# Hybrid SSD and gated-DeltaNet block on 8 cores: four narrow weight units are moved from the SSD stages into four of the heads

## The chip, the cores and the metric

The kernel runs on the 8 cores of one Trainium2 chip. Every core computes 32 of the 256 output tokens; all cores run the same program and exchange nothing. The metric is the device time in microseconds of the slowest core.

## The reference, cut to what matters

The input h has 272 tokens (16 learned ones and 256 given) of 2048 features. All is float32.

```python
proj = rmsnorm(h) @ w_in              # z, xbc, dt, qkv, gate, a, b, merge_logits
y_ssd = group_rmsnorm(SSD(conv(xbc), dt) * silu(z))     # 4 groups of 8 heads of 64
y_gdn = rmsnorm(GDN(conv(qkv), a, b)) * silu(gate)      # 16 heads of 128
m = sigmoid(gate_ssd) * (y_ssd @ w_branch_ssd) + sigmoid(gate_gdn) * (y_gdn @ w_branch_gdn)
h = h + m @ w_out
q = rmsnorm(h) @ w_query              # scores against product keys, best 16 experts of 8 heads
out = rmsnorm(h + experts(rmsnorm(h), q))
```

GDN is a chunked gated delta rule that goes from chunk to chunk over all tokens, so every core needs k and v of all 272 tokens; z, gate, the merge logits, the branch, output and query products are needed only for a core's own 32 tokens.

## The kernel before, in words

**Units and quarters.** All weights pass once through the core in one stream, in the order in which TensorE (PE) uses them. The stream is made of *units*. A *wide* unit (k, v, B, x) is a block of 128 output features for all 272 tokens; it has 4 *quarters*. A *narrow* unit (q, C, gate, z, mix_gdn, mix_ssd, branch_gdn, branch_ssd, out, query) is a block of 512 output features for the own tokens (64 columns of tokens for q and C, 32 for the others); it has 16 quarters. There are 804 quarters, 212 wide and 592 narrow. A wide quarter has four items (L428, 16 matmul records), a narrow one is a single item (L476, 8 records). Two quarters are one transfer of 512 KB, 402 in all.

**The ring.** SyncE issues the transfers (L407) into a ring of 16 slots. Transfer i waits until the two quarters of transfer i - 16 are done on PE (L406), then PE waits for the landing before it uses the first of its quarters. So SyncE is never more than 16 transfers ahead of PE.

**The written order.** `weave` merges wide and narrow quarters by a plan of letters: W is a wide quarter, 1 is a quarter of a W (one item), N a narrow quarter. Every string of a plan is what PE does at one step (`fill(n)`) between two steps of the serial chain of a head (GDN) or of an SSD group, whose matmuls wait for VectorE (DVE) and ScalarE (ACT). A head is one stage with the plan `G_PLAN`: 8 W (k and v of the next head) and 16 N in four clusters `NNNN` at steps 7, 11, 14 and 17. The last head has `G_PLAN_LAST` (20 W, 16 N). Then come three SSD stages with `S_PLANS` of 20 W and 16, 48 and 32 N, of groups 0, 1 and 2 (the W of a stage are B and x of the next group), and a fourth stage, of group 3, with 32 N and no W. After it everything is narrow: branch_ssd, out and query, 64 quarters each. Quarter 580 is the first of the fourth stage.

**A narrow unit's way out.** ACT copies its sums out of its PSUM bank (`take_out`, L839), PE transposes them back into the bank (`turn`, L502), DVE copies the result out (`take_in`, L1095) and raises `narrow_in`. PE turns a unit two quarters after its end (`TURN_LAG`). The next unit in the same bank waits for `narrow_in` of the unit before. All narrow units up to quarter 580 share bank 1.

**Steps of the SSD stages that the prediction speaks of.** PE: transposes of x and the C times B product (L699) after ACT's Silu of B and x (L1006, L1007), which needs the last x unit's copy (L833) and its four convolution taps on DVE (L1183, L1178); in group 0 a sum over squares (L709), which needs ACT's square (L1018), and ACT comes to that only when it has copied out the x unit of the same `fill(1)`; the product with the weights of the chunk (L724); the first branch_gdn unit, which needs the normalised and gated o_all (DVE, L1433 to L1439). In a head: L631 is the last matmul step before cluster 14.

**The end.** Behind the stream the 32 token columns' experts are gathered by indirect DMAs (GpSimd) and applied (DVE L1637, PE L799 and L806).

Of the kernel before, what the change touches and what calls it, by code (L numbers as in the profile page):

```python
# [32 lines left out]
GDN_HEADS, DK = 16, 128  # L33
# [16 lines left out]
QUARTERS = []  # L50


def unit(kind, n):
    UNITS.append((kind, n))
    return [(len(UNITS) - 1, part) for part in range(4 if kind in WIDE else KT)]
# [14 lines left out]
def weave(plan, wide, narrow):  # L70

    letters = "".join(plan).replace("1" * QT, "W")
    assert letters.count("W") == len(wide) and letters.count("N") == len(narrow) and "1" not in letters, plan
    wide, narrow = iter(wide), iter(narrow)
    QUARTERS.extend(next(wide if letter == "W" else narrow) for letter in letters)
# [2 lines left out]

G_PLAN = ("", "", "1111", "111", "111", "111", "111", "NNNN", "11", "1", "1", "NNNN", "11", "11", "NNNN", "11", "11",
          "NNNN", "11", "11", "")  # L80
G_PLAN_LAST = ("W", "W", "W", "W", "NNNN", "W", "W", "W", "W", "NNNN", "W", "W", "WW", "W", "NNNN", "W", "W", "WW",
               "W", "NNNN", "WW")
S_PLANS = (
    (),
    ("WWWW", "WWWWNNNN", "WWWWNNNN", "WWWW", "WWWW", "NNNN", "NNNN", ""),
    ("WWWWNNNNNNNN", "WWWWNNNNNNNN", "WWWWNNNNNNNN", "WWWWNNNNNNNN", "WWWW", "NNNNNNNN", "NNNNNNNN", ""),
    ("WWWWNNNNNNNN", "WWWWNNNNNNNN", "WWWWNNNNNNNN", "WWWW", "WWWW", "NNNNNNNN", "", ""),
    ("NNNN", "NNNN", "NNNN", "NNNN", "", "", "", ""))


K_TAPS_AT = (9, 10, 11, 12)
# [6 lines left out]
weave(("W" * 8,), unit("k", 0) + unit("v", 0), [])  # L98
G_STARTS, S_STARTS = [], []

for _h in range(GDN_HEADS - 1):
    _j, _i = divmod(_h, 4)
    _kind, _n = (("gate", _j), ("mix_gdn", _j), ("q", _j + 1) if _j < 3 else ("C", 0), ("mix_ssd", _j))[_i]
    G_STARTS.append(len(QUARTERS))
    weave(G_PLAN, unit("k", _h + 1) + unit("v", _h + 1), unit(_kind, _n))

_narrow = {1: (("z", 1),), 2: (("z", 2), ("branch_gdn", 0), ("branch_gdn", 1)), 3: (("z", 3), ("branch_gdn", 2)),
           4: (("mix_ssd", 3), ("branch_gdn", 3))}
for _g in range(SSD_GROUPS):
    (S_STARTS if _g else G_STARTS).append(len(QUARTERS))  # L110
    _wide = unit("B", _g)
    for _b in range(XB):
        _wide += unit("x", XB * _g + _b)
    weave(S_PLANS[_g] if _g else G_PLAN_LAST, _wide, sum((unit(*u) for u in _narrow[_g]), []) if _g else unit("z", 0))
S_STARTS.append(len(QUARTERS))
# [5 lines left out]
N_QUARTERS = len(QUARTERS)  # L121
UNIT_NO = {u: i for i, u in enumerate(UNITS)}
IS_WIDE = [kind in WIDE for kind, _ in UNITS]
ENDS = [max(q for q, (u, _) in enumerate(QUARTERS) if u == i) + 1 for i in range(len(UNITS))]
# [10 lines left out]
BANK = [2 * (COUNT[u] % 2) if IS_WIDE[u] else LAST_UNITS.index(u) % 2 if u in LAST_UNITS else 1 for u in range(len(UNITS))]  # L135
# [3 lines left out]
TURN_LAG = 2  # L139
TURN_AT = {}  # L140
for _u in range(len(UNITS)):
    if not IS_WIDE[_u]:
        _last = UNITS[_u] in (("out", 3), ("query", 3))
        TURN_AT[ENDS[_u] - 1 + (0 if _last else TURN_LAG)] = _u
WIDTH = {kind: BACK if kind in ("q", "C") else OWN for kind, _ in UNITS}

WIDES = {q for q in range(N_QUARTERS) if IS_WIDE[QUARTERS[q][0]]}


ITEMS = [sum(QT if q in WIDES else 1 for q in range(p)) for p in range(N_QUARTERS + 1)]  # L150


def g_plan(h):

    return G_PLAN if h < GDN_HEADS - 1 else G_PLAN_LAST


def g_end(h, n):

    return G_STARTS[h] + quarters_of(g_plan(h)[:n + 1])  # L160
# [25 lines left out]
def build(nc, xT_d, w_d, down_d, up_d, const_d, w_fin_d, out_d):  # L186
    ctx = ExitStack()
    with ctx:
# [231 lines left out]
        def _(pe):  # L420
# [91 lines left out]
            def mixer_g(h):  # L512

                def fill(n):
                    items(ITEMS[G_STARTS[h]] + items_of(g_plan(h)[:n + 1]))
                    if h + 1 < GDN_HEADS and n == G_SUMS_AT:
                        norm_sums(h + 1)
# [1322 lines left out]
```

How the kernel before makes its waits and increments, by code:

```python
        @block.sync  # L396
        def _(sp):
            for part in range(4):
                ks = slice(part * QT, (part + 1) * QT)
                sp.dma_start(xT[:, ks, :], xT_d[:, ks, :]).then_inc(X_IN[part], 16)
            sp.dma_start(const[:, :], const_d).then_inc(K["const_in"], 16)
            for half in range(N_QUARTERS // 2):
                if half >= RING:
                    for q in (2 * (half - RING), 2 * (half - RING) + 1):
                        sp.wait_ge(K["quarter_done"], q + 1)
                sp.dma_start(ring[:, half % RING, :], w_d[half]).then_inc(W_IN[half % RING], 16)
            sp.wait_ge(K["quarter_done"], Q_AT)
            for b in range(4):
                sp.dma_start(w_fin[b * OWN:(b + 1) * OWN, :], w_fin_d[0:1, b * 512:(b + 1) * 512].partition_broadcast(OWN)) \
                    .then_inc(K["fin_in"], 16)
            sp.wait_ge(K["out_done"], 1)
            for b in range(2):
                sp.dma_start(out_d[:, b * 512:(b + 1) * 512], out_sb[b * OWN:(b + 1) * OWN, :]).then_inc(K["out_in"], 16)
            sp.wait_ge(K["out_in"], 64)
# [21 lines left out]
            def wide_k(q, k):  # L438
                u, part = QUARTERS[q]
                kind, n = UNITS[u]
                half, out = q // 2, PA[BANK[u]]
                if k == 0:
                    if part == 0 and BEFORE[u] is not None:
                        pe.wait_ge(K["wide_in"], COUNT[BEFORE[u]])
                    if kind == "rates":
                        pe.wait_ge(K["normed"], part + 1)
```

## Time and profile before

| what | value |
|---|---|
| time before, median of 3 runs | 1095.96 us (1095.76 to 1097.87) |
| profiled execution: time | 1096.26 us |
| profiled execution: span of the slowest core (core 2) | 1094.4 us (all cores: 1087.0 to 1094.4) |
| PE busy | 930.7 us, 85% |
| PE weight load busy | 612.7 us, 56% |
| DVE busy | 463.4 us, 42% |
| ACT busy | 276.9 us, 25% |
| GpSimd busy | 159.1 us, 15% |
| stream transfers: count, size, median time to landing | 402, 512 KB, 7.8 us |
| mean granted TensorE clock, core 2 | 0.848 |

The span goes from the first to the last instruction of a core; the profiled execution's own time is 1.9 us longer. The granted clock is a share of 2.4 GHz: 1.00 is 2.4 GHz, 0.50 is 1.2 GHz. The page's slices of 27.4 us show the shape: PE is at nine tenths and more from slice 1 to slice 26, then at six or seven tenths; the DMA engines are at six to eight tenths in the heads and at nine and more from the middle of the SSD stages to the end.

```
PE   1889999999999999999999999986676647766665
PEclk9999999999999999999999999996556665555555
DMA  9978777887788887778676799999999989999996
```

### The profile page before, as it was taken

Reading aid. Unit: us, or ns where it says so; the run is one execution under the profiler, and the core shown is the slowest. Engines: PE = TensorE matmul, PEld = TensorE weight load, DVE = VectorE, ACT = ScalarE, POOL = GpSimd, SP = SyncE. Lnnn points to the kernel's source line nnn. Section 1 sums busy time; section 2 is a strip of 40 time slices with the busy share of each in tenths; the row PEclk is TensorE's granted clock in tenths of the full one; section 3 lists DMA queues with packets and bytes.
Section 4 is the critical chain, followed back from the end, with each engine's and each line's share of the span. In section 5 each row is a group of like instructions: output and inputs, shape, how many; then the busy total and the mean of one; then the engine's idle time right before and its main releaser. Section 6 shows DMA issues by size and latency. Waiting matters only on the chain.

```text
span 1094.4 us, 28263 instructions; the slowest of 8 cores (1087.0 to 1094.4 us)
## 1 busy us (share of the span) xinstructions
PE 930.7 (85%) x12337; PEld 612.7 (56%) x12337; DVE 463.4 (42%) x1196; ACT 276.9 (25%) x660; POOL 159.1 (15%) x234
## 2 busy tenths in 40 slices
PE   1889999999999999999999999986676647766665
PEld 0557777777777777777666767673345432222221
DVE  5255545554555555555433422230001445534432
ACT  5334334333333333333113202040000101100001
POOL 0021211112222221110100000000000033332310
PEclk9999999999999999999999999996556665555555
DMA  9978777887788778887676799999999989999996
GB/s 290 337 136 230 232 218 207 224 218 209 209 227 232 212 217 227 225 238 211 176 203 173 225 301 318 340 287 343 321 326 338 323 261 340 343 340 333 340 342 235
DMA packets 69658, 287.53 MB, mean 263 GB/s; under 512 B 7968, under 2 KB 8032, under 8 KB 61216
## 3 DMA queue, kind: packets, MB, share of 16 engines
q1 hardware_dynamic: 58896, 214.46, 63.7%
q0 software_dynamic: 10464, 71.05, 21.9%
q8 instruction: 97, 1.59, 0.6%
q14 instruction: 25, 0.20, 0.1%
q10 hardware_dynamic: 176, 0.23, 0.1%
HBM read 285.34 MB, written 0.36 MB: 261 GB/s over the span
## 4 chain that ended last, share of the span: by engine, by line
PE 64%; DMA 28%; DVE 4%; issue 3%; ACT 2%; SPq 0%; POOL 0%; POOLq 0%; ACTq 0%; DVEq 0%
PE ps_low L428 20%; PE ps_high L428 20%; DMA ring<-w_stream 12%; DMA ring<-up,arena 12%; PE ps_low L476 10%; PE ps_high L435 4%; DMA arena<-down,arena 2%; PE ps_low L435 1%; DMA arena<-const 1%; PE ps_high L799 1%; PE ps_low L806 1%; PE ps_low L576 1%; DVE arena L1340 1%; PE ps_low L502 1%; PE ps_low L583 1%
## 5 line engine op out<-in xcount | busy, mean ns | idle before, releaser
L476 PE MATMUL ps_low<-ring,arena 128*32 128x128 f32 (+1 forms) x4416 | 212.8, 320 | 46.4 <-DMA ring<-w_stream 42.5
L428 PE MATMUL ps_high<-arena,ring 128*64 128x272 f32 x1728 | 232.7, 397 | 5.3 <-DVE arena L1130 5.3
L428 PE MATMUL ps_low<-arena,ring 128*64 128x272 f32 x1664 | 213.4, 400 | 0.0
L476 PEld LDWEIGHTS ps_low<-ring,arena 128*32 128x32 f32 (+1 forms) x4416 | 142.7, 124 | 101.6 <-DMA ring<-w_stream 61.5
L428 PEld LDWEIGHTS ps_high<-arena,ring 128*64 128x64 f32 x1728 | 126.5, 138 | 49.8 <-DVE arena L1130 6.1
L428 PEld LDWEIGHTS ps_low<-arena,ring 128*64 128x64 f32 x1664 | 119.7, 139 | 55.3 <-issue 6.7
L1637 DVE SCALAR_TENSOR_TENSOR arena<-arena,ps_high 128x2048 f32<-128x2048 f32 x32 | 73.2, 2288 | 98.8 <-PE ps_high L799 98.8
L806 PE MATMUL ps_low<-ring,arena 128*32 128x512 f32 x256 | 61.9, 1058 | 52.3 <-DMA ring<-up,arena 49.7
L1715 POOL DMA_INDIRECT arena<-down,arena x32 | 30.2, 942 | 440.8 <-DVE arena L1598 354.0
L1178 DVE SCALAR_TENSOR_TENSOR arena<-arena 128x272 f32<-128x272 f32 (+1 forms) x216 | 90.3, 445 | 3.8
L799 PE MATMUL ps_high<-hf_hl,token_of 64*128 64x512 f32 x128 | 66.3, 667 | 8.6 <-DVE arena L1637 8.5
L799 PEld LDWEIGHTS ps_high<-hf_hl,token_of 64*128 64x128 f32 x128 | 36.9, 318 | 65.2 <-issue 34.9
L435 PEld LDWEIGHTS ps_high<-arena 128*64 128x64 f32 x1472 | 62.9, 138 | 18.3 <-issue 5.8
L1095 DVE COPY arena<-ps_low 128x128 f32<-128x128 f32 x32 | 9.3, 292 | 150.5 <-PE ps_low L502 150.3
L435 PE MATMUL ps_high<-arena 128*64 128x64 f32 x1472 | 69.0, 222 | 0.6 <-DVE arena L1314 0.6
L1655 POOL DMA_DIRECT2D arena<-gcs_scratch x16 | 9.3, 580 | 332.7 <-PE ps_high L658 210.5
L806 PEld LDWEIGHTS ps_low<-ring,arena 128*32 128x32 f32 x256 | 7.2, 139 | 76.2 <-issue 60.8
L839 ACT COPY arena<-ps_low 128x128 f32<-128x128 f32 (+1 forms) x37 | 10.0, 270 | 148.7 <-PE ps_low L476 148.7
L1067 ACT ACTIVATE arena<-arena 128x1 f32<-128x1 f32 x32 | 6.5, 203 | 156.8 <-DVE arena L1637 156.8
L1183 DVE TENSOR_SCALAR arena<-arena 128x272 f32<-128x272 f32 (+1 forms) x24 | 9.1, 395 | 83.3 <-ACT arena L833 83.3
L428 PE MATMUL ps_low<-arena 128*64 128x128 f32 (+2 forms) x496 | 35.6, 256 | 4.5 <-DVE arena L1237 4.5
L1233 DVE RECIPROCAL arena<-arena 128x101 f32<-128x101 f32 (+1 forms) x48 | 37.3, 781 | 3.6 <-ACT arena L919 3.0
(265 smaller groups left out, 1011.1 us busy)
## 6 DMA issues: line engine op xcount, KB each, us to landing
ring<-w_stream SPq DMA_DIRECT2D x402, 512.0 KB, 7.8
arena<-gcs_scratch POOLq DMA_DIRECT2D x16, 192.0 KB, 8.4
arena<-xT SPq DMA_DIRECT2D x4, 544.0 KB, 7.6
arena<-const SPq DMA_DIRECT2D x1, 1024.0 KB, 14.6
arena<-gcs_scratch POOLq DMA_DIRECT2D x1, 512.0 KB, 17.4
arena<-down,arena POOLq DMA_INDIRECT x32, 32.3
ring<-up,arena POOLq DMA_INDIRECT x32, 34.0
arena<-xT POOLq DMA_DIRECT2D x1, 256.0 KB, 10.5
```

Source lines behind the costliest of these rows:

```text
L428: last = mm(out[g, :], lhsT[:, g], rhs, start=start, stop=stop)
L435: last = mm(out[g, :], lhsT, rhs, start=True, stop=True)
L476: last = mm(out[j * width:(j + 1) * width, 0:cols], tokens, ring[:, half % RING, at:at + cols], start=(part == 0), stop=(part == KT - 1))
L502: last = tr(out[:, i * P:(i + 1) * P], sums[:, i * P:(i + 1) * P], ident)
L576: last = tr(m[1][:, c * Q:(c + 1) * Q], vkq[:, c * Q:(c + 1) * Q], ident)
L583: last = mm(m[0][g, at_half(c)], T[:, c, :], ident[:, g], start=True, stop=True)
L799: last = mm(ps_high[:, cols], tokens, hf_hl[0:2 * OWN, cols], start=True, stop=True)
L806: last = mm(ps_low[b * OWN:(b + 1) * OWN, 0:512], up_w[:, t % A_RING, :], up_rows[:, t % U_RING, b * 512:(b + 1) * 512], start=False, stop ...
L1178: V.scalar_tensor_tensor(out=out, in0=raw, scalar=wcol, in1=out, op0=ALU.mult, op1=ALU.add) \
L1233: V.reciprocal(kq_rn[:, cols], kq_rn[:, cols]).then_inc(K["kq_rec"], 1)
L1637: V.scalar_tensor_tensor(out=rows_in, in0=rows_in, scalar=1.0, in1=ps_high[:, :], op0=ALU.mult, op1=ALU.mult, accum_out=acts[:, t:t + 1]). ...
L1715: return pool.indirect_dma_start(out, None, table, bass.IndirectOffsetOnAxis(ap=expert_u[:, t:t + 1], axis=0))
```

## The change

Four narrow units, z 1, z 2 and z 3 (one in each of the first three SSD stages) and mix_ssd 3 (in the fourth), go to heads 3, 7, 11 and 14, as a second narrow unit beside the one that each of these heads has: mix_ssd 0 and z 1, mix_ssd 1 and z 2, mix_ssd 2 and z 3, C and mix_ssd 3. These heads take the plan `G_PLAN_TWO`, the same as `G_PLAN` with clusters of eight N in the place of four. The SSD stages keep only branch_gdn: unit 0 at the end of the first stage (one run of 16 N at steps 5 and 6), unit 1 in the second stage, in the plan that the first stage had (clusters of 4, 4 and 8), nothing in the third, units 2 and 3 in the fourth. Since two units of a head now follow each other in one bank with one W quarter between them, the first is turned one quarter after its end; a unit's turn is taken as far back as the next quarter in its bank allows, at most two.

The number of units, quarters, transfers and instructions is the same. Quarter 580 is still the first of the fourth stage, with the same 368 narrow quarters ahead of it.

```diff
+G_PLAN_TWO = ("", "", "1111", "111", "111", "111", "111", "NNNNNNNN", "11", "1", "1", "NNNNNNNN", "11", "11", "NNNNNNNN",
+              "11", "11", "NNNNNNNN", "11", "11", "")
+G_SECOND = {3: ("z", 1), 7: ("z", 2), 11: ("z", 3), 14: ("mix_ssd", 3)}
 S_PLANS = (
     (),
+    ("WWWW", "WWWW", "WWWW", "WWWW", "WWWW", "NNNNNNNN", "NNNNNNNN", ""),
     ("WWWW", "WWWWNNNN", "WWWWNNNN", "WWWW", "WWWW", "NNNN", "NNNN", ""),
-    ("WWWWNNNNNNNN", "WWWWNNNNNNNN", "WWWWNNNNNNNN", "WWWWNNNNNNNN", "WWWW", "NNNNNNNN", "NNNNNNNN", ""),
-    ("WWWWNNNNNNNN", "WWWWNNNNNNNN", "WWWWNNNNNNNN", "WWWW", "WWWW", "NNNNNNNN", "", ""),
+    ("WWWW", "WWWW", "WWWW", "WWWW", "WWWW", "", "", ""),
     ("NNNN", "NNNN", "NNNN", "NNNN", "", "", "", ""))
...
+def g_plan(h):
+
+    return G_PLAN_LAST if h == GDN_HEADS - 1 else G_PLAN_TWO if h in G_SECOND else G_PLAN
...
-    weave(G_PLAN, unit("k", _h + 1) + unit("v", _h + 1), unit(_kind, _n))
-
-_narrow = {1: (("z", 1),), 2: (("z", 2), ("branch_gdn", 0), ("branch_gdn", 1)), 3: (("z", 3), ("branch_gdn", 2)),
-           4: (("mix_ssd", 3), ("branch_gdn", 3))}
+    weave(g_plan(_h), unit("k", _h + 1) + unit("v", _h + 1),
+          unit(_kind, _n) + (unit(*G_SECOND[_h]) if _h in G_SECOND else []))
+
+_narrow = {1: (("branch_gdn", 0),), 2: (("branch_gdn", 1),), 3: (),
+           4: (("branch_gdn", 2), ("branch_gdn", 3))}
...
-        TURN_AT[ENDS[_u] - 1 + (0 if _last else TURN_LAG)] = _u
+
+        _room = next((q for q in range(ENDS[_u], N_QUARTERS) if BANK[QUARTERS[q][0]] == BANK[_u]), N_QUARTERS) - ENDS[_u]
+        TURN_AT[ENDS[_u] - 1 + (0 if _last else min(TURN_LAG, _room))] = _u
```

## Rows read from the trace of the kernel before

**Rows 1.** Windows of core 2: engines' busy us, granted clock, DMA share, GB/s

```profile
460.00:489.20 29.20, 28.97 (x489) 21.35 (x485) 15.86 (x47) 11.05 (x27) 5.64 (x10) 1.00 0.84 225
569.90:615.90 46.00, 46.00 (x527) 31.96 (x525) 19.66 (x40) 11.29 (x22) 0.00 (x0) 1.00 0.62 176
615.90:669.00 53.10, 53.10 (x783) 37.11 (x779) 15.01 (x38) 8.57 (x20) 0.00 (x0) 1.00 0.98 304
669.00:718.00 49.00, 49.00 (x659) 35.22 (x659) 13.38 (x34) 8.30 (x19) 0.00 (x0) 1.00 0.96 317
715.00:720.00 5.00, 4.36 (x108) 3.32 (x104) 2.22 (x5) 2.22 (x4) 0.00 (x0) 1.00 0.70 214
720.00:725.00 5.00, 3.78 (x36) 3.35 (x40) 2.50 (x4) 4.26 (x11) 0.00 (x0) 0.66 1.01 277
740.00:885.00 145.00, 97.56 (x1545) 59.85 (x1545) 24.40 (x91) 9.45 (x24) 1.86 (x2) 0.60 0.98 322
885.00:1094.40 209.40, 132.96 (x431) 49.34 (x431) 91.62 (x152) 20.30 (x73) 58.32 (x63) 0.51 0.95 322
```

**Rows 2.** PE waits of the whole span: engine, line, releaser: us, times, longest

```profile
PE ps_low L614 <- DVE arena L1340: 3.5, 15, 0.2
```

**Rows 3.** Timeline of PE in one head: start, us, line, tiles, count, idle before

```profile
460.23 0.33 PE L502 MATMUL ps_low<-arena 128*128 128x128 f32 x1
...
478.94 0.39 PE L631 MATMUL ps_low<-arena 128*64 128x64 f32 x4
479.26 1.08 PE L476 MATMUL ps_low<-ring,arena 128*32 128x128 f32 x32
480.27 0.73 PE L428 MATMUL ps_high<-arena 128*64 128x304 f32 x4
```

**Rows 4.** Timeline of PE in the SSD stages

```profile
588.07 1.13 PE L709 MATMUL ps_high<-arena 128*128 128x512 f32 x2
...
613.98 1.96 PE L476 MATMUL ps_low<-ring,arena 128*32 128x128 f32 x64
...
716.11 2.39 PE L476 MATMUL ps_low<-ring,arena 128*32 128x128 f32 x80
...
721.22 0.81 PE L699 MATMUL ps_low<-arena 128*128 128x128 f32 x4 [1.87 <-ACT arena L1007]
...
724.46 3.06 PE L476 MATMUL ps_low<-ring,arena 128*32 128x128 f32 x96
```

**Rows 5.** Timeline of ACT in the SSD stages

```profile
587.38 0.63 ACT L1018 ACTIVATE arena<-arena 128x512 f32<-128x512 f32 x1
...
616.28 1.28 ACT L1006 ACT_TABLE_LOAD   x1
...
719.72 1.34 ACT L1006 ACTIVATE arena<-arena 128x1360 f32<-128x1360 f32 x1
```

**Rows 6.** Timeline of DVE in a head and in the SSD stages

```profile
460.60 0.29 DVE L1095 COPY arena<-ps_low 128x128 f32<-128x128 f32 x1 [1.01 <-PE ps_low L502]
...
612.40 0.69 DVE L1439 TENSOR_TENSOR arena<-arena 128x512 f32<-128x512 f32 x1
...
614.96 1.58 DVE L1178 SCALAR_TENSOR_TENSOR arena<-arena 128x272 f32<-128x272 f32 x3
```

**Rows 7.** Stream transfers (L407), issued 716 to 719: count, starts, us to landing

```profile
L407 SPq DMA_DIRECT2D ring<-w_stream x5: 328/365/569, 716.3 to 718.4; - x5
...
DMA to landing us min/median/max: 4.1/7.8/11.0
```

**Rows 8.** Stream transfers (L407) issued from 725.3 to 725.9

```profile
L407 SPq DMA_DIRECT2D ring<-w_stream x2: 328/487/646, 725.5 to 725.9; - x2
...
DMA to landing us min/median/max: 8.0/8.8/9.6
```

**Rows 9.** Stream transfers (L407) issued from 745 to 860

```profile
L407 SPq DMA_DIRECT2D ring<-w_stream x73: 387/1264/4707, 743.5 to 859.9; - x73
```

More of the change, by code:

```diff
@@ L150 @@
 ITEMS = [sum(QT if q in WIDES else 1 for q in range(p)) for p in range(N_QUARTERS + 1)]
-def g_plan(h):
-    return G_PLAN if h < GDN_HEADS - 1 else G_PLAN_LAST
 def g_end(h, n):
```

## The prediction, made before the changed kernel was run

> **What bounds the kernel now.** I read the windows by stage first. Up to about 718 us PE is busy all the time at a granted clock of 1.00, in a head (460 to 489.2: 28.97 of 29.20 us) as in the SSD stages (46.00 of 46.00, 53.10 of 53.10, 49.00 of 49.00) [rows 1]. The reader should see that the DMA column behaves otherwise: share 0.84 and 225 GB/s in the head, 0.62 in the first SSD stage, then 0.98 and 0.96 with 304 and 317 GB/s in the second and third, where narrow quarters are dense. So the stream is at its limit there, and still PE loses nothing, since the ring holds transfers in advance. From 740 to 885 PE is busy for 97.56 of 145 us and the DMA share is 0.98 at 322 GB/s [rows 1]: the stream sets the pace. After 885 come the experts, 209.4 us, which the change does not touch.
>
> So there are two regimes: PE-bound up to quarter 580 (the end of the third SSD stage, at time T = 718.1 us, the eighth quarter of the run that begins at 716.11 [rows 4]) and stream-bound soon after. What ends the stream is T, plus how far the ring is ahead at T, plus the rate. Third view, the issues of the stream. One transfer of 512 KB at 322 GB/s takes 1.63 us, and 73 issues from 743.5 to 859.9 make 1.62 us each [rows 9]; I use 1.62. The five issued from 716.3 to 718.4 land 4.1 us later at best and 11.0 us at worst [rows 7]: the ring had just been nearly full (4.1 us is a transfer with nothing ahead of it), and the last of them has about six others ahead.
>
> **The change, part by part.** Moving quarters does not alter T by itself: quarter 580 has 368 narrow quarters ahead of it in both kernels, and the same number after it. PE is busy on both sides of the move. So the 64 quarters that leave the SSD stages arrive in the heads. A cluster of 4 costs 1.01 us from its start to the next instruction (479.26 to 480.27 [rows 3]), one of 8 has 1.96 us in place of 1.08 [rows 3, 4], that is 0.22 us for each quarter and 0.13 us for the switch between kinds.
>
> 1. Heads: 16 clusters grow by 4 quarters, 16 x 0.88 = +14.1 us.
> 2. SSD stages: 64 quarters go, -14.1 us, and the clusters fall from 12 to 4, 8 x 0.13 = -1.0 us.
> 3. Turns ahead of quarter 580: five before, six after (branch_gdn 2 stays behind, mix_ssd 3 comes), +0.3 us at 0.33 us for the transpose [rows 3].
> 4. The hand-over in bank 1, four times. The first unit's turn stands ahead of L631, and cluster 14 now waits for `narrow_in`. Path: transpose 0.33, DVE starts 0.04 later, copy 0.29 (460.23 to 460.89 [rows 3, 6]), some 0.05 back: 0.71 us. PE has the transpose's issue (0.25) and L631 (478.94 to 479.26, 0.32 [rows 3]) in it, so it waits 0.15 us. Bounds: 0, and 1.0 us if DVE gets there late. Behind the waiting matmul stand the cluster and step 15's product, whose inputs DVE has meanwhile. I take 4 x 0.15 = +0.6 us.
> 5. L709 in the first SSD stage. ACT's square runs from 587.38 to 588.01 [rows 5], since ACT first copies the x unit of the same step; PE arrives at 588.07 [rows 4], and only because a cluster of four stands between. Without it PE is there 1.01 us earlier and waits: +1.0 us (0 to 1.1).
> 6. The first branch_gdn unit comes right after step 4 of the first SSD stage. o_all is ready at 612.40 + 0.69 = 613.09 [rows 6] and PE reaches that place at 613.98 [rows 4]; both hang on the same product (L724) and move together. Cover of 0.9 us left, cost nothing; if DVE lost it, the excess would be paid once.
>
> Sum at T: 14.1 - 15.1 + 0.3 + 0.6 + 1.0 = **+0.9 us**, T' = 719.0.
>
> 7. The queues. SyncE issues the same 402 transfers. In a two-unit head 20 transfers go with 29.2 + 3.5 = 32.7 us of PE, 1.64 us each against 1.62: just balanced, and most of them fall into its second half, so the ring gives up about 5 of its 16 and has them back in the next head, which takes 12 in 29.2 us. PE sees no empty ring. The row broadcast that GpSimd orders for the next head shares the DMA engines; if it came late, DVE's and ACT's work on the next head's first step would, and PE would show it as a wait at the head's start. Its issue stays where it is, so I cost it at nothing.
> 8. The fourth SSD stage. Before, the last x unit ends 716.1, N8 and N4 follow, and PE stands 1.87 us until 721.22 for the Silu [rows 4]: 5.1 us after the x unit. There ACT's table load came late, behind a narrow unit's copy (Silu 719.72 [rows 5]). Now no narrow unit stands between. ACT loads the table while DVE does its taps, as at 616.28, before the taps of 614.96 + 1.58 end [rows 5, 6]. Then copy 0.4, taps 2.1, Silus 1.55: 4.0 us after the x unit, which is T' itself. The transposes begin at T' + 4.0 (bound 5.0), after 1.0 us of N4, so PE stands 3.0 us and not 1.87.
> 9. The ring. In the third stage there are now only W: two quarters in 3.7 us against 1.62 for a transfer, so the ring is full at T', some 5 transfers further than before. That is what the change gains. But the stage begins with N4, which frees two slots; all is landed by about T' + 8, and the next slot is free 4.3 us after the transposes begin (721.22 to 725.5 [rows 4, 8]), at T' + 8.3 = 727.3. It lands 4.1 us later, 731.4. Before, the same transfer was issued at 725.5 and landed 8.0 us later, 733.5 [rows 8]: **-2.1 us**. Of five transfers of gain some three are lost to a full ring with an idle queue.
> 10. Restart. Between the landing at 716.3 + 4.1 = 720.4 [rows 7] and 733.5 there are 7 transfers, 13.1 us where 1.62 each give 11.3: after the short rest the stream ran at 277 GB/s for 5 us [rows 1] and lost 1.8 us. Before, that lay ahead of 733.5; now it lies behind 731.4. I charge **+1.8 us** once more (bounds 0 and 3.6).
>
> The stream and all that follows end -2.1 + 1.8 = -0.3 us from before, 1096.26 - 0.3 = 1095.96 in terms of the profiled execution. The median of the runs is 0.3 us below that execution, so I say **1095.7 us**.
>
> The Trainium skill, "DMA: Bandwidth & Descriptors" (the part on the two cost components of a DMA), gives an alone-standing transfer about 2.0 us fixed and the rest by bytes at 436 GB/s, an estimate of 3.2 us for 512 KB. The trace has 4.1, a little above. By the page's figure term 9 would be 0.9 us better.
>
> **The rivals.**
> - *Faster, 1093 us (0.17).* The full ring is worth what it seems: no second restart loss (term 10 at 0), hand-overs free. -2.1 - 0.6 = -2.7, 1093.3. For it: the five transfers are really there. Against: 277 GB/s right after the rest.
> - *Slower, by the bank hand-over in the heads (0.15).* If DVE takes the transposed unit late, PE waits 1.0 us four times, +3.4, and if such a wait lowers the clock, each also costs what the 1.87 us wait did: 0.66 over 720 to 725 [rows 1] is 3.4 us at 1.2 GHz, 1.7 us of work. 4 x 1.7 = 6.8, together 10 us: 1106; half of it, 1101. [...] Against: DVE idles before L1095 [rows 6]. The Trainium skill, "TensorE: Matmul & The Clock Gate" (section on oscillation), says that waits between short bursts bring the clock down again; the 0.60 from 740 to 885 agrees.
> - *Slower, by lost cover in the SSD stages (0.10).* The wait at L709 drops the clock (+1.7), the table load does not run ahead (+1.0), the restart costs twice (+1.8): 1100. L709's clock alone gives 1097.4, within the noise.
> - *Much faster, 1045 to 1090 us (0.02).* The 32 moved transfers, 52 us of stream, vanish from the bound part. Against: PE had no idle time where they stood [rows 1].
>
> **How the numbers follow.** What can be told from no change here is 0.2%, 2.2 us. Forecast (no change) 0.56. Faster 0.17 + 0.02 = 0.19, slower 0.25. Terms 4, 5, 8 and 10 at their good ends give 1093, at the bad ends without a clock drop 1100; range 1093.2 to 1100.
>
> **What would show it.** Right: T' 718 to 720; PE waits of about 1 us at L709 on ACT and 3 us at L699; narrow clusters at step 14 waiting 0.1 to 0.3 us on DVE's L1095; a DMA gap just ahead of 727, then under 300 GB/s; the last transfer lands within 1.5 us of before. Wrong: a clock under 1.00 in the two-unit heads, PE waiting for the ring before 730, or T' over 722.

## The result, and the profile after

The changed kernel took 1099.66 us (median of 9 runs) where the kernel before took 1097.34 on the same chip (9 runs): ratio 1.003, 95% interval 1.0018 to 1.0043. It is slower by 0.2 to 0.4%; no change and 1095.7 us was the forecast. A second measurement gave 1.0027 (1.0015 to 1.0039; e12_after_again below). In some executions the cores of one die, or of both, ran at a lower granted clock and took longer: the medians hold these, the ratios and intervals leave them out (by those left, the medians are 1099.6 and 1096.0 us), and of e5, e6 and e8 below, where the kernel before too took 1118.11 us, only cores 0 to 3 are read, whose die was undisturbed, while e7 had no such die. The changed kernel's profiled execution took 1101.6 us, the span of its slowest core (core 3) is 1099.8 us. A few lines have moved by eight: L484 is the narrow matmul (L476 before), L436 the wide one (L428), L510 a turn (L502), L639 was L631, L707 was L699, L717 was L709, L415 is the stream's issue.

Windows of core 3: a head with two units, a head with one, the three SSD stages up to quarter 580, the restart of the stream, the stream-bound part, the experts. Columns as in [rows 1].

```profile
161.50:195.90 34.40, 33.94 (x621) 25.40 (x619) 16.64 (x48) 11.44 (x28) 6.72 (x11) 1.00 0.79 244
351.40:380.60 29.20, 28.97 (x491) 21.36 (x489) 15.86 (x47) 11.05 (x27) 5.64 (x10) 1.00 0.76 227
592.80:639.40 46.60, 45.59 (x527) 32.24 (x527) 20.27 (x41) 11.30 (x23) 0.00 (x0) 1.00 0.44 139
639.40:684.30 44.90, 44.90 (x523) 31.50 (x523) 13.21 (x33) 8.01 (x18) 0.00 (x0) 1.00 0.80 247
684.30:725.00 40.70, 40.70 (x397) 28.38 (x401) 12.33 (x32) 7.64 (x17) 0.00 (x0) 1.00 0.57 181
728.00:733.00 5.00, 3.99 (x41) 3.60 (x45) 2.42 (x4) 4.05 (x11) 0.00 (x0) 0.66 0.75 229
745.00:890.00 145.00, 96.12 (x1597) 61.31 (x1585) 24.40 (x91) 9.45 (x24) 1.03 (x1) 0.63 1.00 325
890.00:1099.80 209.80, 133.71 (x447) 49.72 (x447) 91.62 (x152) 20.31 (x73) 59.02 (x63) 0.51 0.95 322
```

The SSD stages now take 46.6, 44.9 and 40.7 us where they took 46.00, 53.10 and 49.00 [rows 1], and the stream has slack in them (0.80 and 0.57 against 0.98 and 0.96). The head with one unit is as before to the digit (28.97 of 29.20 us). The one with two units takes 34.4 us. PE's clock is 1.00 in all of these windows up to quarter 580 (and from 95 to 720 us on each of the eight cores), so the rival in which waits lower the clock in the heads didn't happen. The stage with the 1.0 us wait at L717 has 1.00 too.

PE's waits on the same core up to 735 us: engine, line, releaser, then us in total, times, longest.

```profile
PE ps_low L436 <- DVE arena L1245: 4.5, 1, 4.5
PE ps_low L622 <- DVE arena L1348: 3.5, 15, 0.3
PE ps_low L707 <- ACT arena L1015: 3.0, 1, 3.0
PE ps_low L484 <- issue: 1.9, 3, 1.3
PE ps_high L717 <- ACT arena L1026: 1.0, 1, 1.0
PE ps_high L443 <- DVE arena L1322: 0.6, 1, 0.6
PE ps_high L436 <- issue: 0.6, 1, 0.6
```

L622 is [rows 2] again, 15 times. L707 and L717 are the waits that steps 8 and 5 had foretold, 3.0 and 1.0 us. New are the two rows that end in "issue": PE stands, and nothing that the profile shows releases it. Before, no core has such a row between 60 and 718 us; now each of the eight has, 1.0 to 3.8 us in sum. (The list counts only gaps above some size; the lengths of the heads, below, count all.)

The place of the first of them, in the timeline of PE on core 3 (start, us, line, tiles, count, idle before):

```profile
180.03 1.96 PE L484 MATMUL ps_low<-ring,arena 128*32 128x128 f32 x64
...
183.79 1.08 PE L436 MATMUL ps_high<-arena,ring 128*64 128x272 f32 x7
184.81 0.33 PE L510 MATMUL ps_low<-arena 128*128 128x128 f32 x1
185.07 0.45 PE L639 MATMUL ps_low<-arena 128*64 128x64 f32 x4
185.52 0.64 PE L484 MATMUL ps_low<-ring,arena 128*32 128x128 f32 x14
186.38 1.72 PE L484 MATMUL ps_low<-ring,arena 128*32 128x128 f32 x50 [0.23 <-issue]
...
191.18 2.21 PE L484 MATMUL ps_low<-ring,arena 128*32 128x128 f32 x64
```

The cluster of eight at 180.03 runs through in 1.96 us. The one at 185.52 stops after 14 of its 64 matmuls, in the middle of a quarter that has landed, and goes on at 186.38. Nothing of the program lies between those two matmuls. Something does in the trace's records of DMA: queue q8, which the page calls "instruction".

```profile
q8 instruction: 97, 1.59, 0.6%
```

97 packets of 16 KB for the 24,674 instructions of PE and PEld: one for each 254. On core 3 such a packet started at 184.15, landed at 185.05, and PE went on 1.3 us later. The stops of all eight cores stand at eight instructions, most of them shared by several cores, and each a multiple of about 126 matmuls (252 instructions) from the others. I read this so: PE had used up one packet and the next wasn't there. The page counts these packets on the same 16 DMA engines as the weights. The page's DMA part for the head with two units on core 3 and for the same head before (core 2), with the median time of a stream transfer from issue to landing as the last column, shows how full those were (first after, then before):

```profile
ring<-w_stream SPq DMA_DIRECT2D x20, 512.0 KB, 9.8
```

```profile
ring<-w_stream SPq DMA_DIRECT2D x12, 512.0 KB, 6.3
```

**Where the time went**, from the events that mark the end of each quarter, means of eight cores. Between the ends of quarters 28 (just ahead of the first head) and 580 lie 654.35 us before (654.20 to 654.75) and 659.65 after (658.1 to 662.4): +5.3. From quarter 580 to the landing of the last of the 402 transfers it is 164.3 before and 162.1 after, -2.2, on the cores whose landings are all recorded (six and five; -2.0 with all eight). The sum, +3.1 us, is near what the runs measured (0.3% of 1096 is 3.3). At quarter 580 14.5 transfers had landed ahead of PE, 10.9 before. The +5.3 by stage:

```
                          before   after    at best (e14, below)
heads 3, 7, 11, together   87.92   103.47   100.51
head 14                    31.62    36.66    36.50
head 4 (follows head 3)    29.19    29.81    29.31
three SSD stages          148.07   132.15   132.16
last head                  51.42    51.31    51.31
```

### The profile page after: what moved, and what is told of

The parts are those of the page before. It is cut to its first block, busy times and chain, and to the rows that moved or that the text cites. A ratio compares the mean times of both kernels' runs of the same rounds, so it can differ in the third digit from the quotient of the medians.

```text
span 1099.8 us, 28263 instructions; the slowest of 8 cores (1086.7 to 1099.8 us)
## 1 busy us (share of the span) xinstructions
PE 931.0 (85%) x12337; PEld 617.0 (56%) x12337; DVE 463.5 (42%) x1196; ACT 277.2 (25%) x660; POOL 159.9 (15%) x234
## 4 chain that ended last, share of the span: by engine, by line
PE 64%; DMA 25%; DVE 4%; issue 4%; ACT 1%; another core or an unknown queue 1%; SPq 0%; POOL 0%; DVEq 0%; POOLq 0%; ACTq 0%
PE ps_low L436 20%; PE ps_high L436 20%; DMA ring<-w_stream 12%; DMA ring<-up,arena 12%; PE ps_low L484 10%; PE ps_high L443 4%; PE ps_high L807 2%; PE ps_low L443 1%; DMA arena<-const 1%; PE ps_low L814 1%; PE ps_low L584 1%; PE ps_low L510 1%; DVE arena L1348 1%; PE ps_low L591 1%
## 5 line engine op out<-in xcount | busy, mean ns | idle before, releaser
L484 PE MATMUL ps_low<-ring,arena 128*32 128x128 f32 (+1 forms) x4416 | 209.9, 318 | 49.5 <-DMA ring<-w_stream 40.7
L436 PE MATMUL ps_high<-arena,ring 128*64 128x272 f32 x1728 | 233.2, 397 | 6.1 <-DVE arena L1138 5.5
L436 PE MATMUL ps_low<-arena,ring 128*64 128x272 f32 x1664 | 212.9, 399 | 0.0
L484 PEld LDWEIGHTS ps_low<-ring,arena 128*32 128x32 f32 (+1 forms) x4416 | 143.9, 124 | 100.4 <-DMA ring<-w_stream 57.7
L436 PEld LDWEIGHTS ps_high<-arena,ring 128*64 128x64 f32 x1728 | 127.2, 138 | 51.2 <-DVE arena L1138 6.3
L436 PEld LDWEIGHTS ps_low<-arena,ring 128*64 128x64 f32 x1664 | 121.5, 139 | 54.1 <-issue 6.4
L436 PE MATMUL ps_low<-arena 128*64 128x128 f32 (+2 forms) x496 | 36.4, 259 | 4.5 <-DVE arena L1245 4.5
## 6 DMA issues: line engine op xcount, KB each, us to landing
ring<-up,arena POOLq DMA_INDIRECT x32, 33.5
```

The costliest lines, as they stand in the source:

```text
L436: last = mm(out[g, :], lhsT[:, g], rhs, start=start, stop=stop)
L484: last = mm(out[j * width:(j + 1) * width, 0:cols], tokens, ring[:, half % RING, at:at + cols], start=(part == 0), stop=(part == KT - 1))
```

## The experiments

The theories: **A**, the wide clusters of narrow matmuls use up a packet faster than it can be brought, so their density alone does it; **B**, the packets come late, since a head with two units has more stream transfers under way (issued and not landed; counted at each issue in heads 3, 7 and 11: up to ten, 5.5 in the mean; before at most five, 3.2 in the mean). Both explain the stops; they part on what cures them. Where a kernel changes the plan strings, each N is a narrow quarter placed at that step.

**e1_spread**: the same quarters, in clusters of at most four but for one.

```diff
-G_PLAN_TWO = ("", "", "1111", "111", "111", "111", "111", "NNNNNNNN", "11", "1", "1", "NNNNNNNN", "11", "11", "NNNNNNNN",
-              "11", "11", "NNNNNNNN", "11", "11", "")
+G_PLAN_TWO = ("", "", "NNNN1111NNNNNNNN", "111", "111", "111", "111", "NNNN", "11", "1", "1", "NNNN", "11", "11", "NNNN",
+              "11", "11", "NNNN", "11", "11", "NNNN")
```

> The changed kernel with the same units in the same four heads, but the 32 narrow quarters of a two-unit head in seven places of 4 (one of 8, early in the head, away from the others), not four of 8. Theory A (instruction supply): in the changed kernel PE stands inside clusters with no releaser named, on all cores at the same instructions, some 126 matmul records apart, each time shortly after a 16 KB instruction packet; with 4 quarters at a place the density of instructions falls, those waits vanish, a two-unit head takes 33.5 to 34 us on every core in place of 33.5 to 35.9, and quarter 580 comes 2.5 to 4 us earlier (about 720 for 723 us as the mean of the cores). Time about 1096.5 to 1097.5, ratio to before 1.000 to 1.001. Theory B (DMA: the data of 20 transfers in one head crowd the instruction fetch out, or starve the ring): the same 20 transfers go through the same head, so the waits stay, ratio 1.003.

Measured: 1101.62 us, ratio 1.0051 (1.0038 to 1.0064). From quarter 28 to 580 661.45 us, worse than the change (659.65) and worse than either theory had said. The waits went to other packet boundaries and didn't shrink (16.5 us in the list on the eight cores together, 16.9 in the changed kernel); core 2:

```profile
PE ps_high L436 <- issue: 2.0, 1, 2.0
PE ps_low L443 <- issue: 1.3, 1, 1.3
...
PE ps_low L591 <- issue: 0.5, 1, 0.5
```

The largest stand at wide quarters (L436), not in clusters. Thinner clusters alone don't help.

**e2_merged**: the kernel before, its sixteen narrow quarters of a head in two clusters of eight. It has the change's density of clusters, not its number of transfers.

```diff
-G_PLAN = ("", "", "1111", "111", "111", "111", "111", "NNNN", "11", "1", "1", "NNNN", "11", "11", "NNNN", "11", "11",
-          "NNNN", "11", "11", "")
+G_PLAN = ("", "", "1111", "111", "111", "111", "111", "", "11", "1", "1", "NNNNNNNN", "11", "11", "NNNNNNNN", "11", "11",
+          "", "11", "11", "")
```

> The kernel before, with the four clusters of 4 narrow quarters of each of its first 15 heads merged into two of 8, at steps 11 and 14. No second unit, no hand-over in a bank, 12 transfers per head as before. Theory A (instruction supply): two clusters of 8 with one W quarter and chain steps between them are as dense in instructions as in the changed kernel, so PE shows waits without a releaser inside or right after the second cluster in at least some heads, 0.3 to 2 us each, and quarter 580 comes 2 to 8 us later than 718. Theory B (DMA crowding): with 12 transfers in a head the waits do not appear; quarter 580 within 1 us of 718, but for named waits on DVE or ACT in steps 7 and 17, which lost their cover.

Measured: 1114.65 us, ratio 1.0175 (1.016 to 1.019), but not for want of instructions. No core has a wait "issue" in the heads, although one packet was used up in 5.28 us there (5.8 at the least in the changed kernel). So density alone, theory A, doesn't do it. A large part of the loss has names; core 2:

```profile
PE ps_low L428 <- DVE arena L1371: 6.8, 15, 0.5
PE ps_high L428 <- DVE arena L1365: 4.9, 15, 0.5
```

Two waits of 0.3 to 0.5 us in each of 15 heads, at the end of the head, where step 17 had lost its cluster: 11.7 us of the 18.7 that quarter 580 comes later. Step 7 had lost one too and shows no wait. The other 7 us aren't explained.

**e3_cover**: the changed kernel; in the fourth SSD stage the merge unit's 16 quarters stand eight, four and four, not four times four, so that eight and not four come ahead of PE's wait for the Silus (I call these quarters the wait's cover).

```diff
-    ("NNNN", "NNNN", "NNNN", "NNNN", "", "", "", ""))
+    ("NNNNNNNN", "NNNN", "NNNN", "", "", "", "", ""))
```

> The changed kernel with the fourth SSD stage's 16 first narrow quarters as 8, 4, 4, 0 in place of 4, 4, 4, 4. The PE wait at L699 for the Silu (3.0 us) then has 0.9 us more of narrow work ahead of it and two more slots are freed before it. By terms 8 to 10 of the prediction the queue stops before the wait ends: with two more transfers ordered it goes on, and the stream's last transfer lands 2 to 3 us earlier, ratio to before about 1.001. Rival: what PE does around the wait is worth nothing, as the stream makes up for it or the order of landing is set elsewhere: ratio stays at 1.003.

Measured: 1096.36 us, ratio 1.0004 (0.9994 to 1.0013). Up to quarter 580 as the changed kernel (659.41). Behind it the last transfer lands at 159.6 us where it took 162.1: four ring slots come free at once (quarter 588 is done 1.9 us after quarter 580, against 8.1), so transfer 308 lands at +9.3 us and not at +12.1. The gain is in the tail, as expected, and leaves the loss of the heads as it was.

**e4_three**: e1_spread's plan (so not the change's clusters) with three units moved instead of four; z unit 1 stays in the first SSD stage, and each stage keeps sixteen narrow quarters.

```diff
-G_SECOND = {3: ("z", 1), 7: ("z", 2), 11: ("z", 3), 14: ("mix_ssd", 3)}
+G_SECOND = {7: ("z", 2), 11: ("z", 3), 14: ("mix_ssd", 3)}
...
-_narrow = {1: (("branch_gdn", 0),), 2: (("branch_gdn", 1),), 3: (),
+_narrow = {1: (("z", 1),), 2: (("branch_gdn", 0),), 3: (("branch_gdn", 1),),
```

> A third layout: z 1 stays in the first SSD stage with its clusters of 4, 4 and 8 (cover for L709), only z 2, z 3 and mix_ssd 3 go into heads 7, 11 and 14, in the spread plan of the run e1_spread; the three SSD stages have 16 narrow quarters each (z 1, branch_gdn 0, branch_gdn 1), with 8 of them behind the last W of the third. Theory A: no waits in clusters, no wait at L709, the Silu's wait back at 1.9 us: quarter 580 at 718 to 719.5 and a ring that is fuller than before by about 3 transfers: last transfer 1 to 2 us earlier than before, ratio 0.998 to 1.000. If the moves into heads cost by their data and not by their density, quarter 580 is at 721 or later and the ratio 1.002.

Measured: 1101.66 us, ratio 1.0056 (1.0043 to 1.0069), 658.45 us from quarter 28 to 580, with waits on "issue" in heads 7 and 11. Moving less doesn't pay in this plan: the ring is less full at quarter 580 (11.0 transfers ahead, 14.5 in the changed kernel), and the stops remain.

**e5_cap**: the changed kernel with a cap on the transfers under way: SyncE issues a transfer only when the third before it has landed, up to transfer 289.

```diff
+                    if half < 290:
+                        sp.wait_ge(W_IN[(half - 3) % RING], 16 * ((half - 3) // RING + 1))
                 sp.dma_start(ring[:, half % RING, :], w_d[half]).then_inc(W_IN[half % RING], 16)
```

> The changed kernel with one more wait on SyncE: up to transfer 289 (before quarter 580) a stream transfer is issued only when the third one before it has landed, so at most three are under way at a time. PE's instructions, their order and density are the same. What the runs so far show: the kernel before with clusters merged to 8 (run e2_merged) uses a packet of 256 PE instructions in 5.3 us with no unexplained wait, the packet starting 0.6 to 1.8 us after PE enters the packet before it; in the changed kernel the packet starts 3.7 to 5 us after, and only there PE waits. Theory B2 (instruction packets queue behind stream transfers, and only a dense stretch of narrow quarters notices): the packets start early again, waits without a releaser go from 2 to 6 us per core to under 1 us, two-unit heads take 33.5 us on all cores, quarter 580 comes at 719.5 to 720.5 as the mean of the cores (723.1 now), ratio 1.0005. Theory A (density alone): nothing changes, ratio 1.003. Rival: the cap slows the stream so that PE waits for the ring: quarter 580 later than 723.

Measured: 1117.55 us; for e5 to e8 no ratio is given. On cores 0 to 3 heads 3, 7 and 11 took 33.5 us each, no wait "issue" was left in the heads, and quarter 580 was done at 718.8 us in the mean (723.1 in the changed kernel).

**e6_cap_cover**: e5 with e3's row. 

> e5_cap and e3_cover together: the cap on transfers under way up to quarter 580, and 8 narrow quarters ahead of the fourth stage's wait. If the two causes are separate their gains add: from 1.003, -0.0025 by the cap (waits in the two-unit heads) and -0.0026 by the cover (the queue does not run empty): ratio 0.997 to 0.999, faster than both kernels. If the cover's gain came from the same waits, ratio 1.000.

1114.43 us. Cores 0 to 3: quarter 580 at 718.9 to 721.8, the 804th quarter 161.6 to 162.9 us later.

**e7_before_cover**: the kernel before with e3's row. 

> The kernel before with the fourth stage's plan as 8, 4, 4, 0. There the ring is not full at quarter 580 (five transfers behind what it could be), so the queue is not about to run empty: by the prediction's term 9 the cover is worth little, PE's wait falls from 1.9 to 1.0 us, the stream's last transfer within 1 us of before, ratio 0.999 to 1.000. If the cover works in some other way than by the full ring, it gives here what it gave the changed kernel, 0.997 to 0.998.

1118.58 us. The tail, from quarter 580 to the 804th, is 166.6 us where the kernel before has 166.4: without a full ring the row seems to give nothing. That is an indication, not a measurement.

**e8_three_cap_cover**: z unit 1 left in the first SSD stage, the others in heads 7, 11, 14 in clusters of eight, with cap and cover. 

> Three two-unit heads (7, 11, 14) in the changed kernel's plan of four clusters of 8, z 1 left in the first SSD stage as cover for L709, 16 narrow quarters in each SSD stage of which 8 stand behind the last W of the third, with the cap and with 8, 4, 4 in the fourth stage. Against e6_cap_cover: no wait of 1.0 us at L709, one hand-over less, the Silu's wait nearly gone (8 + 8 quarters ahead of it), but the ring some 3 transfers less full at quarter 580. Quarter 580 at about 718.5; ratio 0.9965 to 0.9985. If the full ring is worth more than the waits, it is behind e6_cap_cover.

1119.25 us. Cores 0 to 3: quarter 580 at 718.2 to 719.4, but the tail is 165.1 to 167.2: the ring isn't full at quarter 580 (11.0 transfers ahead), and what the tail had gained is gone. So it is behind e6, as the other branch of its expectation had it.

**e9_cap_again** (e5's kernel), **e10_cap_cover_again** (e6's), **e11_before_cap** (the kernel before with the same two lines) and **e12_after_again** (the changed kernel) were timed beside a kernel before at 1097.62 us.

> The changed kernel with at most three of its 512 KB weight transfers under way up to transfer 290. On the chip of e5_cap only one die was undisturbed, so the time is still open; this run is for it. Theory B (an instruction packet of the TensorE queue starts late when many stream transfers are under way, and the engine stands for it in the two-unit heads): no wait on PE in a head that has no releaser, two-unit heads 33.5 us against 34.1 to 34.9 in the changed kernel, the last head ended (quarter 580 done) at 718.8 us against 723.1, and a time of 1095.5 to 1097 where the kernel before has 1096: ratio 0.9995 to 1.001, and 2.5 to 4 us below the changed kernel. Theory A (the density of the narrow matmuls alone does it): heads and time as in the changed kernel, ratio 1.003.

> The cap of three transfers and the merge units of the last SSD stage in clusters of 8, 4 and 4 (16 as before) ahead of the transposes' wait. Theory B with the full ring after the change: both gains add, quarter 580 done at 719 to 720 us and the rest 162 us instead of 164.6: a time 2 to 3 us under the kernel before, ratio 0.997 to 0.9985. If the two gains share a cause, it is no better than the better one of them alone: ratio 1.000. If a late transfer takes the gain back in the fourth SSD stage: 0.999 to 1.001.

> The control: the kernel before with the same cap and nothing else. Theory B: the kernel before has no wait on PE for its instructions, so the cap can give nothing, ratio 0.9995 to 1.0005 and quarter 580 done at 718.0 us as before. A rival (the cap helps any kernel of this form, by calmer memory or by the order of the transfers, and the gain of e5_cap says nothing of the change): ratio 0.996 to 0.998, with quarter 580 done at 713 to 716 us. If the cap starves the stream: waits on PE for a landing in the heads and a ratio over 1.001.

> The changed kernel as it is, on the same chip as e9_cap_again and e10_cap_cover_again, so that what the cap takes off is read beside it: all theories give the ratio of the first measurement, 1.002 to 1.004, with 0.5 to 4.6 us of waits on PE without a releaser in the heads of every core and quarter 580 done at 721 to 727 us. If it is 1.000 here, the loss belonged to the chip on which it was first measured.

```
                      us        ratio (95%)                quarter 28 to 580
e12_after_again     1100.89   1.0027 (1.0015 to 1.0039)   659.31
e9_cap_again        1098.52   1.0006 (0.9997 to 1.0015)   656.14
e10_cap_cover_again 1095.34   0.9978 (0.9969 to 0.9987)   656.23
e11_before_cap      1104.38   1.0059 (1.0046 to 1.0073)   654.33
```

The cap took 3.2 us off the heads and 0.2% off the time, and no core of e9 has a wait "issue" between 60 and 718 us (two in all on the cores of e10). e10 beats the kernel before. The control e11 fits none of its expectations in full: the heads ended where they had, without a wait for a landing, but the time rose by 6 us. The issues of e11 from 669 to 718 us (core 6; the window as the page's DMA part, the stream's row last) against those of before (core 2) in the same window tell why:

```profile
DMA packets 3695, 13.54 MB, mean 276 GB/s; under 512 B 406, under 2 KB 406, under 8 KB 3689
...
ring<-w_stream SPq DMA_DIRECT2D x35, 512.0 KB, 6.6
```

```profile
DMA packets 4252, 15.52 MB, mean 317 GB/s; under 512 B 479, under 2 KB 479, under 8 KB 4246
...
ring<-w_stream SPq DMA_DIRECT2D x30, 512.0 KB, 10.9
```

With three under way the stream makes 276 GB/s and not 317 (from 669 to 700 us, before the cap ends with transfer 289 at 706, 273 and 328). In the SSD stages of the kernel before it needs the 317: at quarter 580 4.2 transfers were ahead instead of 10.9. So e11's time says nothing of the heads alone.

**e13_before_cap_heads** has e11's cap for transfers 16 to 211 alone, **e14_cap_heads_cover** is e10 with the cap up to 241, **e15_cap_six** the changed kernel with `half - 6` for `half - 3`.

> The kernel before with the cap of three on the transfers 16 to 211 alone, which are those of the heads; from the SSD stages on the ring runs free. In e11_before_cap the heads ended when they did before (quarter 580 done at 717.7 us), but only 4 transfers were ahead there instead of 11, and the tail was 8 us longer: the cap had throttled the stream in the SSD stages, so it was no clean control. Theory B (there is nothing in the heads of the kernel before that the cap could give back, and it costs only where the stream runs at its full rate): ratio 0.9995 to 1.001, quarter 580 done at 717.5 to 718.5 us, 11 transfers ahead there. Rival (a cap in the heads helps or hurts any kernel): ratio under 0.998 or over 1.002.

> e10_cap_cover_again with the cap on the transfers 16 to 241 alone (to the last head with two units). Theory B: the heads are as there (33.5 us with two units), and the SSD stages of the changed kernel had their ring full with the cap too (14.5 ahead), so the time is the same or a little less: ratio 0.996 to 0.998. Rival (the cap of the last head and of the SSD stages was part of the gain, through calmer memory for all cores): ratio over 0.9985, with waits that have no releaser in the last head or the SSD stages.

> The changed kernel with at most six transfers under way instead of three, up to transfer 290. In its two-unit heads up to ten had been issued and not landed, 5.5 in the mean; in the kernel before at most five, 3.2 in the mean. Theory B, graded (an instruction packet starts the later, the more transfers are under way): the packets start after 3 to 5 us at most instead of 7, two-unit heads between 33.5 and 34.5 us, quarter 580 done at 720 to 722 us, ratio 1.001 to 1.002. If it is a threshold over six: as with three, heads 33.5 and ratio 1.000 to 1.001. If the number under way has no part in it: as the changed kernel, ratio 1.003, quarter 580 done at 723.

```
                      us        ratio (95%)                quarter 28 to 580
before              1096.28
e13_before_cap_heads 1096.49  1.0000 (0.9991 to 1.0009)   654.50
e14_cap_heads_cover  1092.92  0.9965 (0.9953 to 0.9978)   655.97
e15_cap_six          1099.33  1.0026 (1.0016 to 1.0036)   658.19
```

e13: in the kernel before the cap gives nothing and costs nothing in the heads (two waits "issue", 0.3 and 0.7 us, on all its cores together). e15 missed its expected ratio (1.001 to 1.002), and its time can't be told from the changed kernel's; up to quarter 580 it stands between that and three under way, nearer to the change (658.19 between 659.65 and 656.14). So the effect looks graded, by one profiled execution of each. What was graded is the start of the packets. For the packet whose first instruction stands in the cluster at 191.18 shown above, means of eight cores:

```
                     starts after the one before     PE goes on      this stretch
                     is entered (range)              after landing   of PE takes
changed kernel       4.3 us (3.4 to 5.6)             1.37 us         6.61 us
at most six          4.0    (3.6 to 4.7)             1.25            6.37
at most three (e9)   2.8    (1.5 to 3.9)             2.20            5.94
e14                  2.6    (1.7 to 3.3)             2.34            5.90
```

At this boundary PE went on 1.2 us after the landing at the earliest in the changed kernel (1.0 in e15, 0.8 in e12); 4.3 + 1.0 (the packet itself) + 1.4 is the 6.6 us that the stretch takes, against 5.9 us of work. In e14 the packet is there in time on all eight cores, in e9 on seven. The number under way isn't the whole of it: near 666 us the kernel before uses up a packet in 5.9 us with three to seven transfers under way, and there the packet starts at most 1.6 us after the one before was entered, and PE doesn't stop. What else sets the start is open.

The fastest version is e14. Its core 2, the same place as above (two lines lower in the file, L486 for L484), and the same windows:

```profile
184.11 0.33 PE L512 MATMUL ps_low<-arena 128*128 128x128 f32 x1
184.37 0.45 PE L641 MATMUL ps_low<-arena 128*64 128x64 f32 x4
184.82 1.96 PE L486 MATMUL ps_low<-ring,arena 128*32 128x128 f32 x64
...
189.86 1.96 PE L486 MATMUL ps_low<-ring,arena 128*32 128x128 f32 x64
```

```profile
160.80:194.30 33.50, 33.26 (x621) 25.08 (x618) 16.64 (x48) 11.31 (x28) 6.73 (x11) 1.00 0.73 218
679.00:719.70 40.70, 40.70 (x397) 28.38 (x401) 12.34 (x32) 7.64 (x17) 0.00 (x0) 1.00 0.56 182
723.00:728.00 5.00, 4.28 (x64) 3.85 (x68) 2.91 (x5) 3.75 (x11) 0.00 (x0) 0.71 0.96 265
740.00:880.00 140.00, 95.33 (x1550) 59.85 (x1554) 24.39 (x91) 9.44 (x24) 0.42 (x1) 0.62 0.99 326
```

The cluster runs through, heads 3, 7 and 11 take 33.5 us on every core, and the restart of the stream shows a DMA share of 0.96 where the changed kernel has 0.75 in about the same five microseconds of the stage. By the events the last transfer lands 160.3 us after quarter 580 (164.3 before), and quarter 580 comes 1.6 us later: -2.4. The runs of the ratio say -3.1 (1092.92 against 1096.04). The events are means of eight cores, a run's time is its slowest core: over those runs the mean core's span went from 1091.32 to 1088.99 us (-2.3, as the events say), the slowest core's from 1094.32 to 1091.13 (-3.2). In e12 and e4, where the stops fall unevenly on the cores, it goes the other way: mean core +2.1 and +4.1 us, slowest +3.3 and +5.5.

## Why the prediction was wrong, by its own steps

The step that failed is **7**, which costs the queues at nothing, since PE sees no empty ring. The ring was indeed never empty in the heads, and 20 transfers in such a head do balance. But their number under way rose, and the packets with PE's own instructions came too late. The trace of before held the 97 packets on the queue "instruction", and the step had counted only transfers that the program issues. This was 3.7 of the +5.3 us (659.65 against 655.97 in e14).

- Step 1, +14.1 for the grown clusters, holds where the packets come in time: a cluster of eight took 1.96 us.
- Steps 3 and 4, the turn and the hand-over, were mis-sized. On core 2 of the kernel before, 1.02 us lie between the start of the last product ahead of L631 and that of the cluster in head 3 (181.21 to 182.23) and 0.92 in head 14; e14 has 1.73 us in head 3 (183.09 to 184.82) and 1.85 in head 14, where two transposes stand. That is 0.71 and 0.93 us where the steps give 0.33 + 0.15. From the transpose to the cluster it took the 0.71 us of step 4 (184.11 to 184.82), but the transpose starts 1.02 us after that product where L631 had started after 0.70. With e14 the heads cost +17.5 us (the table: 12.6 + 4.9) against 16.0 in the sum (14.1 + 0.6 and four turns at 0.33).
- Step 2 was a little too small in the other direction: SSD stages and last head gave -16.0 us with all waits in them, the steps give -15.1 (-14.1 - 1.0 + 1.0 and three turns less). Without the packets, by e14, the sum at quarter 580 would have been +1.6, not +0.9.
- Step 5: L717 waits 1.0 us, as said. Step 6: no wait shows at the place.
- Step 8: the transposes begin at 729.01 on core 3 where quarter 580 is done at 725.0: +4.0 us after it, and PE stands 3.0 us, both as said.
- Step 9: the next free slot is used at 733.29, +8.3 us after quarter 580, as said. Transfer 308 lands at +12.1 us (said: +12.4) against +15.4 before. But the ring was only 3.6 transfers fuller at quarter 580 (14.5 against 10.9), where the step says 5. Step 10 was too dear: of those 3.3 us the last transfer keeps 2.0 to 2.2, so the restart took back 1.1 to 1.3, not 1.8.

So the tail came out about 1 us better than forecast, and the part up to quarter 580 4.4 us worse. The slower rivals priced a late hand-over, a lowered clock, lost cover and a second restart, and none a packet of instructions; that 1099.66 us lies near their 1100 is chance. It also lies in the stated range of 1093.2 to 1100, but that range isn't what the bounds give: terms 4, 5, 8 and 10 at their bad ends add 6.3 us, 1102, and at their good ends take off 3.4, 1092.6. Of the signs named ahead, "T' over 722" was the one that told: 723.1 in the mean.

## What to carry to other kernels

Count the transfers under way, not only whether the data is there: here PE's instructions came by DMA too, and where up to ten large transfers were under way and PE used up a packet in 5.9 us, it ran dry of instructions while its operands lay ready. A limit on the transfers under way costs one wait on the issuing engine, but place it only where the stream has slack, since it lowers the rate (276 against 317 GB/s here, 0.6% of the time in e11). And a rearrangement that fills a buffer pays only if the place after it can drain it at once: the same full ring was worth 2.2 us with four narrow quarters ahead of the wait and 4.0 us with eight (e14; in e3 4.7 on the same count).

## What the runs showed of the hardware

TensorE's instructions come in packets of 16 KB, one for about 252 instructions (matmuls and weight loads together). At the boundary in head 3 a packet took 1.0 us in the mean, PE went on 0.8 us (e12) to 1.2 us (changed kernel) after its landing at the earliest, and it started 2.6 to 4.3 us (means of four kernels) after PE had entered the one before, the later the more transfers were allowed under way. A wait of this kind appears in the list of waits as "issue", at a few instructions that most of the cores share. At most three 512 KB transfers under way gave 273 GB/s from 669 to 700 us, where the unlimited queue gave 328.
